# An attention layer in which VectorE forms low-order halves and a gate product ahead of an older step's gated output product

## What was changed

In VectorE's step, the block of step c-3 (the gated output product with its two waits) moves from ahead of the block of step c-1 (two low query halves, two low key halves, the gate product) to behind it. Waits and operations are the same.

```diff
                     dve.scalar_tensor_tensor(out=p0[:, m % 2, 0:n], in0=p1[:, 0:n], scalar=ratio[:],
                                              in1=p0[:, m % 2, 0:n], op0=ALU.mult, op1=ALU.add).then_inc(a_ready, 1)
-                if tail:
-                    m = c - 3
-                    wait(dve, coef_ready, m + 1)
-                    wait(dve, o_stored[m % 2], 16 * (m // 2))
-                    dve.scalar_tensor_tensor(out=og[:, m % 2, :], in0=o_ps, scalar=coef[:, m % 2:m % 2 + 1],
-                                             in1=gate[:, m % 3, :], op0=ALU.mult, op1=ALU.mult).then_inc(og_ready, 1)
                 if mid:
                     m, t = c - 1, tile_of(c - 1)
                     wait(dve, qk_hi, m + 1)
...
                     wait(dve, gate_ready, m)
                     dve.scalar_tensor_tensor(out=gated[:], in0=gtanh[:], scalar=1.0, in1=pj[:, m % 2, 384:512],
                                              op0=ALU.add, op1=ALU.mult).then_inc(proj_free, 1)
+                if tail:
+                    m = c - 3
+                    wait(dve, coef_ready, m + 1)
+                    wait(dve, o_stored[m % 2], 16 * (m // 2))
+                    dve.scalar_tensor_tensor(out=og[:, m % 2, :], in0=o_ps, scalar=coef[:, m % 2:m % 2 + 1],
+                                             in1=gate[:, m % 3, :], op0=ALU.mult, op1=ALU.mult).then_inc(og_ready, 1)
                 if mid and tile_of(c - 1) == SAMPLE:
                     maximum(c - 1, 0)
```

## The program it belongs to

```python
q, k, v, g = split(rmsnorm(x) @ w_in)          # per head 128 columns each
q, k = rope(q), rope(k)                        # two maps of 64 dimensions
p = masked_softmax(q @ k.T * 64 ** -0.5)       # p[0], p[1]
a = p[0] - lam * p[1]
o = a @ v
o = rmsnorm(o, subln) * (1 - lam_init)
x = x + (o * silu(g)) @ w_out
```

## The kernel as it stood

| | |
|---|---|
| median of 3 runs | 859.58 us |
| profiled execution, its own time | 862.67 us |
| its span on the slowest core (core 6) | 861.0 us |
| spans of cores 4 to 7, which share a role | 857.9, 855.5, 861.0, 857.5 us |
| busy in the span: TensorE, VectorE, ScalarE, GpSimd | 91%, 57%, 53%, 30% |
| all 64 output products (L604) | 22.5 us busy, 351 ns each, 83.2 us idle before them, until GpSimd's coefficient |

### One profiled run, no edit

One profiled execution on the slowest core, in us unless ns is written; L12 is line 12 of the kernel. 1 busy time (PEld: TensorE's weight loads), 2 busy tenths in 40 slices (PEclk: granted clock), 3 DMA queues, 4 the chain that ended last, 5 costly groups with the idle time before them and its releaser, 6 DMA issues. The chain is left out here.

```text
span 861.0 us, 12770 instructions; the slowest of 8 cores (710.6 to 861.0 us)
## 1 busy us (share of the span) xinstructions
PE 781.0 (91%) x4132; PEld 632.7 (73%) x4132; DVE 490.6 (57%) x1121; ACT 454.3 (53%) x1299; POOL 256.5 (30%) x530
## 2 busy tenths in 40 slices
PE   3799999999999999999999999995699997797875
PEld 2568888888888888888888888874588886764652
DVE  3578657656766666675765675663334332456513
ACT  4577655656656656666565655663333232347422
POOL 0254344344334343444434433432000000220000
PEclk9899999999999999999999999997699998898798
DMA  7762111111111112111111111110822313646400
GB/s 196 224 160 64 46 35 47 38 37 42 44 40 46 35 35 47 36 49 30 48 38 44 34 52 33 47 23 10 223 83 88 113 48 85 203 125 174 144 10 31
DMA packets 55355, 62.54 MB, mean 73 GB/s; under 512 B 7088, under 2 KB 39728, under 8 KB 55280
## 3 DMA queue, kind: packets, MB, share of 16 engines
q1 hardware_dynamic: 55280, 61.65, 25.9%
HBM read 55.57 MB, written 6.06 MB: 72 GB/s over the span
## 5 line engine op out<-in xcount | busy, mean ns | idle before, releaser
L111 PE MATMUL core_a_pj<-core_wide_h,core_a_xTh 128*128 128x512 f32 x512 | 215.8, 422 | 14.5 <-DVE core_wide_l L544 12.6
L112 PE MATMUL core_a_pj<-core_wide_l,core_a_xTh 128*128 128x512 f32 x512 | 204.3, 399 | 0.0
L113 PE MATMUL core_a_pj<-core_wide_h,core_a_xTl 128*128 128x512 f32 x512 | 204.3, 399 | 0.0
L479 ACT ACTIVATE core_a_p<-core_a_sc,core_a_nmax 128x256 f32<-128x256 f32 (+7 forms) x128 | 94.1, 738 | 55.1 <-DVE core_a_nmax L585 54.5
L111 PEld LDWEIGHTS core_a_pj<-core_wide_h,core_a_xTh 128*128 128x128 f32 x512 | 97.8, 191 | 32.8 <-issue 12.5
L113 PEld LDWEIGHTS core_a_pj<-core_wide_h,core_a_xTl 128*128 128x128 f32 x512 | 97.5, 190 | 24.1
L112 PEld LDWEIGHTS core_a_pj<-core_wide_l,core_a_xTh 128*128 128x128 f32 x512 | 98.0, 191 | 17.9
L465 ACT ACTIVATE core_a_aT<-core_a_tr 128x512 f32<-128x512 f32 (+2 forms) x96 | 47.1, 491 | 119.4 <-PE core_a_tr L371 119.2
L585 DVE TENSOR_REDUCE core_a_nmax<-core_a_sc 128x1 f32<-128x256 f32 (+7 forms) x128 | 93.5, 752 | 8.9 <-PE core_a_sc L355 7.6
L686 POOL TENSOR_TENSOR core_a_roped<-core_a_xcos,core_a_xsin 128x128 f32<-128x128 f32 x128 | 82.7, 665 | 44.5 <-DVE core_a_xsin L632 44.5
L386 PE MATMUL core_a_o<-core_a_v,core_a_aT 128*128 128x128 f32 x576 | 76.5, 279 | 0.6 <-ACT core_a_aT L465 0.6
(11 more groups left out here) (192 smaller groups left out, 1444.5 us busy)
## 6 DMA issues: line engine op xcount, KB each, us to landing
core_a_raw<-in_w_in_a SPq DMA_DIRECT2D x64, 256.0 KB, 2.9
core_p_raw<-in_w_b SPq DMA_DIRECT2D x24, 192.0 KB, 3.3
core_a_xraw<-in_xT SPq DMA_DIRECT2D x8, 512.0 KB, 7.4
core_oin<-in_x SPq DMA_DIRECT2D x8, 512.0 KB, 8.3
scratch_o<-core_a_og SPq DMA_DIRECT2D x64, 64.0 KB, 1.5
core_oin<-scratch_o SPq DMA_DIRECT2D x8, 512.0 KB, 5.9
core_oa_x<-in_x SPq DMA_DIRECT2D x8, 512.0 KB, 4.5
core_w_out_b<-in_w_out_b SPq DMA_DIRECT2D x2, 2048.0 KB, 19.5
```

Of the source, the lines that this page charges most:

```text
L111: pe.matmul(out, stat[0], mov[0], start=first, stop=False)
L112: pe.matmul(out, stat[0], mov[1], start=False, stop=False)
L113: return pe.matmul(out, stat[1], mov[0], start=False, stop=last)
L479: act.activation(dst.rearrange("p (b n) -> p b n", b=len(ch)), sc[:, ch[0][0]:ch[0][0] + len(ch), 0:ch[0][2]], ACT.Exp, bias=nmax[:, mp:mp ...
```

## Forecast, written ahead of the run

The prediction took TensorE to bound the first layer, with one wait for the low halves, in the drain. Most of 1.4 us saved there gave 859.6 - 1.4 = 858.2 us, expected between 856.9 and 859.9.

## Timing with the edit

About level: a run takes 0.38% less time than it did.

The kernel after the change takes 857.66 us (median of 17 runs) against 860.34 us for the kernel before (17 runs): a ratio of 0.9962, 95% interval 0.9950 to 0.9975. That is 3.3 us less (0.0038 x 860.34), between 2.2 and 4.3. The medians differ by only 2.7 us, because the ratio is that of the means of the fast runs (860.56 and 857.33 us), without one execution on each side, of 878.5 and 944.55 us, in the chip's slower state.

A forecast was written before the change was run, and what follows sets the result against it.

The forecast's parts named there:

- the place it named: The drain, in the first step without a projection to hide the chain: TensorE's single wait for low halves, 5.1 us.
- That full steps gain nothing: In nearly all 64 steps the halves are already early enough, so bringing them forward gives TensorE nothing.
- The gain in the drain: In the drain TensorE starts 1.45 us earlier, at about 583.45; most of 1.4 us should reach the end.
- That the drain was the only place: Between 60 and 600 us TensorE waited for the halves only once, in the drain; whole gain 1.4 us.
- a change within 0.2%: Whole kernel: time within 0.2% of before, chance 0.64; the forecast gain was 0.16%.
- The way to slower: Halves slow GpSimd's coefficient chain: TensorE loses 0.1 us in about 60 steps, 6 us, about 865.5 us; slower 0.06.

## Looking back

### Why the prediction was right about the place it named and missed half of the gain

The main cause: TensorE bounds the first layer, and VectorE's low halves of query and key, for which its transposes wait, reach it late, on the cores that set the time, only at the two edges of the pipeline: in the first head (the first 8 of 64 steps) and in the drain (the steps after the last projection). In the drain TensorE's pause fell from 5.06 to 3.56 us. In the first head three steps fell from 8.67, 8.94 and 9.30 us to 7.98, 8.57 and 9.21, together 1.15 us, and the two ahead of them from 15.90 to 15.29 us, 0.6 less (the shortest on any core, since loads at the start lengthen single steps). 1.50 + 1.15 + 0.6 = 3.25 us, and the kernel became 3.3 us faster (2.2 to 4.3). The closeness is partly luck: to the end of the drain's value products the mean gain was 2.0 us and not 1.5, for TensorE's clock differed too, and with 2.0 the sum is 3.8, also inside the interval. With the new order in the drain alone the time was 0.9973 of before (0.9954 to 0.9992), in the first head alone 0.9982 (0.9961 to 1.0004, so not clear of zero by the time alone), in the 56 steps between 0.9999.

- **That full steps gain nothing: right for the cores that set the time.** The prediction argued that TensorE did not wait for the halves there, so that earlier halves were worth nothing. From the ninth step's transposes to the 64th's a core took 476.62 us before and 476.70 after, although VectorE's idle time ahead of the output products, 83.2 us in all 64 steps, lay mostly there. That idle time was no cost. On the cores with 2, 4 and 6 tiles, which end earlier, the new order in the full steps alone saved 19.5, 11.5 and 8.5 us; the prediction's rows were those of the slowest core alone.
- **The gain in the drain: right.** It forecast TensorE's start 1.45 us earlier, from when VectorE was free and the high halves written, and it was 1.50 us. It also said that most of this reaches the end. From the last transposes of a rotated query and key to the end of the drain's value products twelve cores with the long pause took 19.8 to 20.4 us, on average 20.17, and twelve with the short one 16.6 to 20.2, on average 18.14: more than was forecast on average, and nothing on two of the twelve, which ran longer at the lower clock.
- **That the drain was the only place: this step failed.** The sum was 1.4 us where 3.3 was measured, and so a change within 0.2% was called likeliest where the time fell by 0.38%. That the measured 857.66 us is so near to the forecast 858.2 is partly luck: the kernel before, 859.58 us in the 3 runs that the forecast started from, took 860.34 in all 17. The prediction took TensorE's waits from 60 us on and found one wait for the halves. That cut off most of the first head; and there the profile lists most of the pauses not under the low half but as "issue", four of them on the slowest core, 1.6 us, of which three, 1.3 us, come from the order. The rest of the shortening appears in the lengths of the steps and in no listed pause. They arise, as the trace reads, because ScalarE also converts the coming tiles' tokens in these steps, 1.05 us each time. So it squares the old value products 0.37 us after the transposes of the rotated query and key (55.47 against 55.10), while in a full step near 406 us it does so 0.49 us ahead of them (405.88 against 406.37). GpSimd's coefficient, the output product and, in the old order, the halves behind it are all about that much later, and a full step had only about 0.3 us to spare (halves done at 402.32, TensorE there at 402.64). No run took the token work out, so that this reason is not shown.
- **The way to slower: it did not come about.** It supposed that the halves would hold up GpSimd's coefficient chain beside them. In the drain the chain's third instruction took 0.55 us while the halves ran, as it did before with VectorE idle, and in full steps the coefficient was ready before VectorE came to it. The Trainium skill, SBUF — State Buffer, section "Who interferes with whom", says that VectorE contends with GpSimd's reads when both of its inputs lie in SBUF, and not with at most one input there, outside its two-port modes. The trace agrees: the halves read one input from PSUM, and the 0.55 us did not change; beside VectorE's 1.29 us difference of maps, with both inputs in SBUF, the chain's second instruction took 1.04 us, and 0.19 us when VectorE was idle (core 5 after the change):

```profile
591.12 1.29 DVE L598 SCALAR_TENSOR_TENSOR core_a_p<-core_a_p,core_a_ratio 128x1024 f32<-128x1024 f32 x1
591.41 1.04 POOL L696 TENSOR_TENSOR core_a_c<-core_a_c,core_small 128x1 f32<-128x1 f32 x1
...
597.23 0.19 POOL L696 TENSOR_TENSOR core_a_c<-core_a_c,core_small 128x1 f32<-128x1 f32 x1
```

- **The gate product, which moved along, is not a cause that can be seen.** With only the halves ahead of the output product and the gate product behind it, the time was 0.9967 of before (0.9949 to 0.9985) and the pause 3.56 us.

What stays open: how the gain divides between the two places, for the intervals of the single kernels are 0.36 to 0.44% wide, 3 to 4 us; and how much of the first head's 1.75 us, read from the traces, reaches the time.

### What to carry to other kernels

Look for the waits of the engine that bounds the kernel, over its whole stretch from the first step, and treat a pause without a named releaser as one: read in the program what that instruction waits for. A pipeline that hides a late operand in every full step may show it where it fills and drains, so an order that is free in the middle is worth fixing for the edges. Look at cores with other work too: the same order was free in the full steps of the slowest cores and cost 8.5 to 19.5 us in those of three others. When VectorE has two independent blocks, the one that TensorE waits for goes ahead of the one that waits for a slow chain, as long as the later one still meets its own deadline (here with 1.73 us to spare).

### What the runs showed of the hardware that was not expected

TensorE's clock did not always fall after the shorter pause. After the 5.06 us pause it was granted about 0.50 on all twelve cores looked at (cores 4 to 7 of the kernel before and of the two kernels that keep the old order in the drain). After 3.56 us it stayed at 1.00, the 2.4 GHz level, on two of twelve; on the other ten it was 0.50 to 0.63 over the 3 us or so after the restart, mostly or wholly at the 1.2 GHz level. Two of twelve against none of twelve do not show that the shorter pause is the reason. The windows of the restart, kernel after: core 6, then core 5 (stretch, length, busy time of TensorE, weight loads, VectorE, ScalarE, GpSimd, granted clock, DMA share, GB/s).

```profile
583.20:587.80 4.60, 4.59 (x31) 3.70 (x31) 2.94 (x4) 2.52 (x5) 0.46 (x1) 1.00 0.05 14
```

```profile
582.50:587.00 4.50, 4.50 (x15) 3.34 (x15) 1.71 (x3) 1.25 (x3) 0.46 (x1) 0.50 0.05 15
```

From the restart to the end of TensorE's next pause it took 9.0 to 9.8 us at the cores with the longer pause, and 7.40 on the two that kept the clock, but 8.7 to 10.0 on the other ten: on average 9.40 against 8.99, 0.4 us less. To the end of the drain's value products it is 14.7 against 14.2, between 12.7 and 16.3 on single cores, for the clock may fall once more behind that next pause: the last 16 value products took 3.33 us at a granted clock of 0.56 (core 6 before) and 2.01 us at 1.00 (core 5 after). The Trainium skill, TensorE: Matmul & The Clock Gate, section "What's actually happening" in Part 1 on the clock gate, says that the moment of such a change depends on the phase of a monitor that runs freely. The different outcomes of equal pauses here agree with that.
